# Later input segments and norm rows loaded behind the first weight tiles, and the convolution of two segments of layer 0 moved to VectorE

### Which function is being tuned?

```python
def causal_conv(x, w):
    S = x.shape[1]
    xp = jnp.pad(x, ((0, 0), (CONV_WIDTH - 1, 0), (0, 0)))
    y = w[0] * xp[:, 0:S]
    for j in range(1, CONV_WIDTH):
        y = y + w[j] * xp[:, j:j + S]
    return y
...
def hybrid_mixer(x, w_in, b_gate, w_conv, hn_g, w_pool, pool_scale, w_out):
    B, S, _ = x.shape
    u = x @ w_in
    qk = jax.nn.silu(causal_conv(u[..., OFF_Q:OFF_V], w_conv)).astype(jnp.float32)
...
    h = mlstm_chunkwise(q, k, v, i_pre, f_pre).reshape(B, S, N_MLSTM_HEADS, HEAD_DIM)
...
    y_p = multiscale_pool(u[..., OFF_P:D_IN], w_pool, pool_scale)
    return jnp.concatenate([y_m, y_p], axis=-1) @ w_out
...
def reference(x, w_in, b_gate, w_conv, hn_g, w_pool, pool_scale, w_out,
              ln1_g, ln1_b, w_ff1, w_ff2, ln2_g, ln2_b):
    for l in range(DEPTH):
        mix = hybrid_mixer(x, w_in[l], b_gate[l], w_conv[l], hn_g[l], w_pool[l], pool_scale[l], w_out[l])
        x = layer_norm(ALPHA * x + mix, ln1_g[l], ln1_b[l])
        x = layer_norm(ALPHA * x + squared_relu_mlp(x, w_ff1[l], w_ff2[l]), ln2_g[l], ln2_b[l])
    return x
```

### Which lines change?

x of segment 1 and the first norm rows are issued when v, the last of the first five tiles, has landed; x of segments 2 and 3 when the v products of segment 0 are done. The casts and transposes of segments 2 and 3 stand behind norm 1 of segment 0 in their stream. In segment 0 the four o products come ahead of the gates, and pool and gate steps stand later. The diagonal weights of segments 0 and 1 are made once and kept in the free half of H. VectorE convolves from the third segment of layer 0 on (DVE_FROM now counts segments). GpSimd makes its constants before the second tile is issued, and VectorE's casts of segment 0 no longer wait for them.

```diff
-DVE_FROM = 1
+DVE_FROM = 2
 ROWS_US = 7.0
 GT_AT = (1, 2, 4)
-X_AT = (6.0, 46.0, 56.0, 66.0)
+GT_FIRST = (3, 4, 6)
+X_AT = (6.0, 60.0, 105.0, 113.0)
 X_STEP = 2.6
-M_AT = (15.0, 20.0, 32.0, 38.0, 26.0)
+M_AT = (20.0, 26.5, 40.0, 46.5, 33.5)
...
-    add(("gate", 0), ("o", 0), ("o", 1), ("o", 2), ("o", 3), ("proj", 0), ("proj", 1), ("gt0", 0))
+    os = [("o", c) for c in range(4)]
+    add(*(os + [("gate", 0)] if first else [("gate", 0)] + os))
+    add(("proj", 0), ("proj", 1), ("gt0", 0))
     for t in range(8):
         if 0 < t < 7:
             add(("proj", t + 1))
-        if l < DVE_FROM:
+        if l * 4 + s < DVE_FROM:
             add(("conv", t))
         else:
             add(("dconv", t), ("silu", t))
-        if t in GT_AT:
-            add(("gt%d" % (GT_AT.index(t) + 1), 0))
-        if first and t % 2 == 0:
+        at = GT_FIRST if first else GT_AT
+        if t in at:
+            add(("gt%d" % (at.index(t) + 1), 0))
+        if first and t % 2 == 1:
             add(("pool", t // 2))
-        if first and t % 2 == 1:
-            add(("pmap", t // 2))
+            if t > 1:
+                add(("pmap", t // 2 - 1))
     add(("ktr", 0), ("v", 0), ("s", 0))
-    if not first:
-        add(("pool", 0))
+    add(("pmap", 3) if first else ("pool", 0))
...
     norm1, norm2, mixer, mlp = [], [], [], []
-    for s in range(NSEG):
+    order = [(l, s) for l in range(L) for s in range(NSEG)]
+    for s in (0, 1):
         norm1 += norm_stream(0, 0, s, False)
-    order = [(l, s) for l in range(L) for s in range(NSEG)]
     for l, s in order:
         mixer += mixer_stream(l, s)
         norm1 += norm_stream(1, l, s, False)
+        if (l, s) == (0, 0):
+            for later in (2, 3):
+                norm1 += norm_stream(0, 0, later, False)
...
+        def dg_of(g, t):
+
+            return H[:, t, SEG:2 * SEG].rearrange("p (a c) -> p a c", c=128) if g < 2 else DG[t % 2]
+
+        def dg_made(g, t):
+            return (t + 1, 8)[g] if g < 2 else (g - 1) * 8 + t + 1
...
+            def make_dg(g, t):
+                for j in range(4):
+                    c = (g // 4) * 32 + j * 8 + t
+                    ins = e.tensor_scalar(out=dg_of(g, t)[:, j, :], in0=IDENTB[:, :], scalar1=WCVT[:, c:c + 1], scalar2=None, op0=ALU.mult)
+                ins.then_inc(pool_dg, 1)
+
             fill_m(0)
             fill_gw(0)
-            fill_m(1)
-            fill_wp(0)
-            for nm in (4, 2, 3):
-                fill_m(nm)
-            nm = 5
             e.memset(ONESR[:], 1.0).then_inc(consts_made, 1)
             e.memset(NHALF[:], -0.5).then_inc(consts_made, 1)
             e.memset(ONESF, 1.0).then_inc(consts_made, 1)
@@ -707,9 +724,18 @@
                 e.affine_select(out=dst[:], in_=ONESF, pattern=[[1, 128]], compare_op=op, fill=0.0, base=0,
                                 channel_multiplier=-1).then_inc(consts_made, 1)
             q.wait_ge(consts_made, 22)
+            fill_m(1)
+            fill_wp(0)
+            for nm in (4, 2, 3):
+                fill_m(nm)
+            nm = 5
             for kind, l, s, i, b, banks, sq in steps:
                 g = l * 4 + s
-                if kind == "gate":
+                if (kind, g, i) == ("o", 0, 0):
+                    q.wait_ge(params_made, 3)
+                    for t in range(4):
+                        make_dg(0, t)
...
-                    if l < DVE_FROM:
-                        for j in range(4):
-                            c = l * 32 + j * 8 + t
-                            ins = e.tensor_scalar(out=DG[t % 2][:, j, :], in0=IDENTB[:, :], scalar1=WCVT[:, c:c + 1], scalar2=None, op0=ALU.mult)
-                        ins.then_inc(pool_dg, 1)
+                    if g == 0 and t < 4:
+                        make_dg(0, t + 4)
+                    elif 1 < g < DVE_FROM:
+                        make_dg(g, t)
...
-                    if g == 0:
-                        for xs in range(1, NSEG):
-                            load_x(xs)
-                        q.wait_ge(consts_made, 22)
-                        load_g(0)
-                        load_b(0)
+                elif (kind, g, i) == ("v", 0, 0):
+
+                    q.wait_ge(f_landed[m_slot(3)[1]], 16)
+                    load_x(1)
+                    q.wait_ge(consts_made, 22)
+                    load_g(0)
+                    load_b(0)
+                elif (kind, g, i) == ("outp", 0, 0):
+                    done(q, "v", 0, 0, 3)
+                    load_x(2)
+                    load_x(3)
...
+                    xb_in(q, l, s)
                     if kind == "o":
                         W, h = use_m(g, "o"), i
                         ps = bank(banks[0], act_o, g * 4 + i + 1)
@@ -887,10 +918,10 @@
                         ps = bank(banks[0], act_pb, g * 4 + i + 1)
                     else:
                         W, h = use_m(g, "q" if i < 4 else "k"), i % 4
-                        if l < DVE_FROM:
+                        if l * 4 + s < DVE_FROM:
                             ps = bank(banks[0], act_uq, g * 8 + i + 1)
                         else:
-                            ps = bank(banks[0], act_ca, g * 8 + i + 1 - 32 * DVE_FROM)
+                            ps = bank(banks[0], act_ca, g * 8 + i + 1 - 8 * DVE_FROM)
...
-                    q.wait_ge(pool_dg, g * 8 + i + 1)
+                    q.wait_ge(pool_dg, dg_made(g, i))
                     for j in range(4):
-                        ins = e.matmul(ps[:, :], lhsT=DG[i % 2][:, j, :], rhs=UQ[i % 2][:, j:j + 512], start=j == 0, stop=j == 3)
+                        ins = e.matmul(ps[:, :], lhsT=dg_of(g, i)[:, j, :], rhs=UQ[i % 2][:, j:j + 512], start=j == 0, stop=j == 3)
...
+                    if p:
+                        done(q, "conv", 0, 1, 7)
...
-            q.wait_ge(consts_made, 22)
             for kind, l, s, i, b, banks, sq in steps:
                 g = l * 4 + s
                 if kind == "cast0":
@@ -1170,12 +1204,15 @@
                         q.wait_ge(x0_landed[i], 16)
                     if n >= 2:
                         done(q, "tr0", 0, (n - 2) // 4, (n - 2) % 4)
+                    if s > 1:
+                        done(q, "tr1", 0, 0, 3)
                     e.tensor_copy(out=XH[n % 2][:, :], in_=XF[:, n, :]).then_inc(dve_xh0, 1)
-                elif kind == "gate" and s == 0:
-                    if g == 0:
+                elif (kind, g, i) == ("o", 0, 0):
+                        q.wait_ge(consts_made, 22)
                         q.wait_ge(params_made, 1)
```

More of the change, by code:

```diff
@@ L145, in parts @@
     if k == "o":
-        return [("ACT", 1.9 if i == 0 else 0.6, ["PE"], 1)]
+        return [("ACT", 1.9 if i == 0 else 0.6, ["PE"], 1)] + ([("POOL", 9.8, [], 0)] if (l, s, i) == (0, 0, 0) else [])
     if k == "gt0":
@@ L158, in parts @@
         return [("ACT", 0.7, ["PE"], 1)]
-    if k == "proj" and l >= DVE_FROM:
+    if k == "proj" and l * 4 + s >= DVE_FROM:
         last = [("dconv", l, s, i - 2, "DVE")] if i >= 2 else []
@@ L166, in parts @@
     if k == "proj":
-        return [("POOL", 2.9, [("conv", l, s, i - 2, "PE")] if i >= 2 else [], 0),
+        return [("POOL", 2.9 if l * 4 + s > 1 or ((l, s) == (0, 0) and i < 4) else 0.4, [("conv", l, s, i - 2, "PE")] if i >= 2 else [], 0),
                 ("ACT", 0.6, ["PE"] + ([("conv", l, s, i - 2, "PE")] if i >= 2 else []), 1), ("POOL", 0.25, ["ACT"], 0)]
@@ L196, in parts @@
         n = s * 4 + i - 2
-        return [("DVE", 1.1, [("tr0", 0, n // 4, n % 4, "PE")] if n >= 0 else [], 0)]
+        deps = [("tr0", 0, n // 4, n % 4, "PE")] if n >= 0 else []
+        return [("DVE", 1.1, deps + [("tr1", 0, 0, 3, "PE")] if s > 1 else deps, 0)]
     if k in ("tr0", "tr1", "tr2"):
@@ L207, in needs @@
     k, l, s, i = x.kind, x.l, x.s, x.i
-    if k == "gate":
+    if k in ("gate", "o"):
         return [("tr2", l - 1, s, 3, "ACT") if l else ("tr0", 0, s, 3, "ACT")]
@@ L218, in needs @@
     if k == "conv":
-        return [("proj", l, s, i, "ACT"), ("proj", l, s, i, "DG")]
+        dg = {0: ("o", 0, 0, 0, "POOL") if i < 4 else ("proj", 0, 0, i - 4, "POOL"), 1: ("proj", 0, 0, 3, "POOL")}
+        return [("proj", l, s, i, "ACT"), dg.get(l * 4 + s, ("proj", l, s, i, "DG"))]
     if k in ("ktr", "s"):
-        return [("conv" if l < DVE_FROM else "silu", l, s, 7, "ACT")]
+        return [("conv" if l * 4 + s < DVE_FROM else "silu", l, s, 7, "ACT")]
     if k == "oo":
@@ L303, in schedule @@
     free = dict.fromkeys(("PE", "ACT", "DVE", "POOL", "SP", "DMA"), 0.0)
+    free["DMA"] = M_AT[3]
     bank_free = [0.0] * 8
@@ L641, in uq_read @@
             pl, ps_ = (l, s) if i >= 2 else prior(l, s)
-            if pl < DVE_FROM:
+            if pl * 4 + ps_ < DVE_FROM:
                 done(q, "conv", pl, ps_, (i - 2) % 8)
             else:
-                q.wait_ge(dve_cv, 3 * ((pl * 4 + ps_) * 8 + (i - 2) % 8 - 32 * DVE_FROM) + 3)
+                q.wait_ge(dve_cv, 3 * ((pl * 4 + ps_) * 8 + (i - 2) % 8 - 8 * DVE_FROM) + 3)
         def prior(l, s):
```

(25 more changed lines are left out.)

### What does the profiler show before the change?

One profiled execution on the slowest core, in us unless ns is written; L12 is line 12 of the kernel. 1 busy time (PEld: TensorE's weight loads), 2 busy tenths in 40 slices (PEclk: granted clock), 3 DMA queues, 4 the chain that ended last, 5 costly groups with the idle time before them and its releaser, 6 DMA issues.

```text
span 2888.7 us, 48197 instructions; the slowest of 8 cores (2872.9 to 2888.7 us)
## 1 busy us (share of the span) xinstructions
PE 2801.5 (97%) x14770; PEld 1334.6 (46%) x14770; DVE 1849.1 (64%) x4174; ACT 1245.3 (43%) x2012; POOL 591.1 (20%) x1058
## 2 busy tenths in 40 slices
PE   6799999999999999999999999999999999999997
PEld 2444444444444444444444444444444444444443
DVE  2646564676666776767666776667766676667436
ACT  4444535363523645245452554425444254533111
POOL 4343314211111121211211121111111111111000
PEclk9999999999999999999999999999999999999999
DMA  9869898976666765755757566666666566566642
GB/s 205 111 87 155 122 138 131 142 120 95 97 97 103 111 95 88 107 92 98 108 84 113 89 100 100 97 107 97 92 104 98 100 95 105 89 103 107 113 73 73
DMA packets 283505, 306.28 MB, mean 106 GB/s; under 512 B 12120, under 2 KB 274936, under 8 KB 283256
## 3 DMA queue, kind: packets, MB, share of 16 engines
q0 software_dynamic: 272512, 269.04, 63.3%
q1 hardware_dynamic: 10496, 34.09, 4.2%
q10 hardware_dynamic: 248, 0.08, 0.0%
HBM read 563.56 MB, written 8.65 MB: 198 GB/s over the span
## 4 chain that ended last, share of the span: by engine, by line
PE 89%; DMA 5%; DVE 2%; issue 2%; ACT 1%; POOL 0%; another core or an unknown queue 0%; DVEq 0%; ACTq 0%; POOLq 0%; SPq 0%
PE PS L999 29%; PE PS L1009 29%; PE PS L895 14%; PE PS L982 7%; PE PS L937 3%; DMA MR<-w_in 3%; PE PS L991 2%; DMA FR<-w_ff 1%; PE PS L879 1%; DMA GW<-w_in 1%; PE PS L925 1%; PE PS L918 0%; PE PS L965 0%; PE PS L955 0%; PE PS L956 0%
## 5 line engine op out<-in xcount | busy, mean ns | idle before, releaser
L999 PE MATMUL PS<-XB,FR 128*128 128x512 bf16 x4096 | 919.0, 379 | 2.2 <-DMA FR<-w_ff 2.1
L1009 PE MATMUL PS<-FR,H 128*128 128x512 bf16 x4032 | 909.4, 380 | 6.7 <-DVE H L1377 2.8
L999 PEld LDWEIGHTS PS<-XB,FR 128*128 128x128 bf16 x4096 | 396.6, 98 | 464.8 <-issue 6.8
L1009 PEld LDWEIGHTS PS<-FR,H 128*128 128x128 bf16 x4032 | 389.4, 98 | 459.9 <-issue 15.3
L1149 ACT ACTIVATE H<-PS 128x512 bf16<-128x512 f32 x512 | 294.5, 595 | 465.4 <-PE PS L999 465.1
L895 PE MATMUL PS<-XB,MR 128*128 128x512 bf16 x1984 | 465.2, 383 | 10.6 <-DMA MR<-w_in 10.2
L1377 DVE TENSOR_TENSOR H<-H 128x512 bf16<-128x512 bf16 x388 | 165.0, 426 | 382.3 <-ACT H L1149 376.4
L1390 DVE TENSOR_TENSOR XF<-XF,PS 128x512 f32<-128x512 f32 x384 | 256.2, 684 | 139.9 <-PE PS L1009 139.0
L895 PEld LDWEIGHTS PS<-XB,MR 128*128 128x128 bf16 x1984 | 187.6, 98 | 225.2 <-issue 22.7
L1037 ACT ACTIVATE XH<-XF 128x1024 bf16<-128x1024 f32 x112 | 118.5, 1058 | 340.4 <-DVE XF L1371 339.7
L676 POOL DMA_DIRECT2D FR<-w_ff x143 | 129.2, 904 | 597.5 <-PE PS L999 293.2
(11 more groups left out here) (145 smaller groups left out, 2808.8 us busy)
## 6 DMA issues: line engine op xcount, KB each, us to landing
FR<-w_ff POOLq DMA_DIRECT2D x143, 1024.0 KB, 10.5
MR<-w_in POOLq DMA_DIRECT2D x77, 1024.0 KB, 10.2
MR<-w_out POOLq DMA_DIRECT2D x32, 1024.0 KB, 10.8
XF<-x SPq DMA_DIRECT2D x16, 512.0 KB, 16.1
LNG<-ln_g SPq DMA_DIRECT2D x16, 512.0 KB, 6.4
LNB<-ln_b SPq DMA_DIRECT2D x16, 512.0 KB, 8.1
y<-XF SPq DMA_DIRECT2D x16, 512.0 KB, 3.1
FR<-w_in POOLq DMA_DIRECT2D x3, 1024.0 KB, 50.7
```

Of the source, the lines that this page charges most:

```text
L999: ins = e.matmul(ps[:, :], lhsT=W[:, k, (j % 4) * 128:(j % 4 + 1) * 128], rhs=XB[:, k, tok], start=k == 0, stop=k == 7)
L1009: ins = e.matmul(ps[:, :], lhsT=H[:, j, p:p + 128], rhs=W[:, j, :], start=j == 0, stop=j == 7)
```

### How fast was the old version?

| | |
|---|---|
| median time | 2893.07 us |
| the profiled execution: time; span of its slowest core | 2890.5 us; 2888.7 us |
| TensorE matmul busy | 2801.5 us, 97% |
| VectorE busy | 1849.1 us, 64% |
| ScalarE busy | 1245.3 us, 43% |
| GpSimd busy | 591.1 us, 20% |
| VectorE, one multiply-add of the convolution (128 x 512) | 750 ns |
| VectorE busy from 180 to 300 us | 69.1 of 120 us |
| a weight tile, issue to landing, median of the MLP's | 10.5 us |

### What was expected?

TensorE, busy for 97% of the span, was taken to bound the kernel. 22 us from the front plus 12 us from the convolution minus 3 us given back made 31 us, so 2862 us, range 2846 to 2880 us.

### Faster or slower?

Slower: a run takes 0.52% more time than it did.

The kernel became slower: 2909.07 us median against 2892.18 us for the kernel before in the same measurement, ratio 1.0052 with an interval of 1.0039 to 1.0066. The profiled execution took 2909.07 us, its slowest core 2908.0 us.

A forecast was written before the change was run, and what follows sets the result against it.

The forecast's parts named there:

- the credit of 12 us for the convolution: Layer 0, two segments: 13.9 us of matmuls leave TensorE, 36 us go to VectorE, about 60% busy; 12 us credited.
- the gain side of the front: Stretches between 40 and 120 us: most time at the lower clock that goes with gaps should go, within about 22 us.
- The loads: forecast as 22 us gained: Front: moved x and norm loads no longer delay k and v; segment 0 ends near 100 us; about 22 us gained.
- The idle time that was to go: TensorE idle 20.4 of 60 us between 40 and 120 us; tile waits (6 us) and most pool-group waits should go.
- Given back: Front runs earlier into a DMA load near its limit; first tiles of segment 1 and MLP may wait 3 us more.
- The way to the other side: Loads and tiles collide around 70 to 110 us, VectorE's convolution delays segments 2 and 3: 2907 us; slower by over 2% 0.01.
- its 14 us: Extra cost in the slower case, beyond taking back the 31 us gain, giving 2907 us.

### Why was the prediction wrong?

The forecast was 2862 us, and 2909.07 us were measured: slower by 0.52% instead of faster by 1.1%.

**The main cause.** Convolving two segments of layer 0 on VectorE cost more than it saved. The later loads alone, with the whole convolution on TensorE, ran at 0.9946 of the kernel before (2884.1 us); the convolution's move alone at 1.0072 (2920.8 us). On cores at a like clock these are some 10 us gained and some 15 us lost. In the stretch from 180 to 720 us TensorE idled for 16.6 us of 540 us in the kernel before, 32.6 us in the kernel after, 15.7 us with the loads alone, and 36.7 us with the convolution's move alone.

**The step that failed: the credit of 12 us for the convolution (13.9 us leave TensorE, 36 us go to VectorE, which is about 60% busy).** The 13.9 us did leave: TensorE ran 14706 matmuls in the kernel after and 14770 before. But VectorE's free share was the wrong price, as it never got near full: 354.9 of 540 us, 66%. What counted is who waits behind the work. On TensorE a tile's convolution is 0.87 us between projection and silu. On VectorE it is a scaled copy by ScalarE, three dependent multiply-adds (2.46 us) and then the silu, for eight tiles in a row, and the transposes of k wait for the last of them. With VectorE convolving in the order that the planner makes when TensorE convolves, TensorE waited 7.6 us and 5.1 us for those last silus, 12.8 us in two waits, and 11.8 us for ScalarE's casts (XH), where it waited 6.6 us for them with the loads alone; the kernel took 2909.0 us. With two of three multiply-adds cut to 8 columns there, which leaves the convolution incomplete and takes 1.41 us a tile, the two waits fell to 6.9 us and the kernel took 2889.6 and 2892.4 us.

**The planner does not undo this.** Told of the slower chain, it puts 82 groups of eight MLP matmuls ahead of the gates of segment 3, where it put 74. That fills the wait for the silu and opens others: with this order and the convolution on TensorE, so without any of VectorE's extra work, the kernel took 2917.2 us, and TensorE waited 5.4 us for a tile of the MLP and 4.3 us for the transposed norm, as in the kernel after (5.4 and 4.2 us). With this order, cutting the multiply-adds brought the ratio from 1.0052 to 1.0040 only. Work and order do not add up: with the later loads in each, neither stands at 0.9946, the work alone at 1.0052, the order alone at 1.0082, both at 1.0052. Which of the displaced steps costs how much was not taken apart.

**The clock added to it.** Behind a wait the matmuls ran slowly. In the kernel after, eight matmuls at 387.06 us, behind a wait of 3.1 us for VectorE, took 3.57 us; the granted clock from 386 to 391 us was 0.52. Eight at 363.31 us, with no wait ahead of them and the full clock, ended after 1.89 us.

```profile
363.31 1.89 PE L926 MATMUL PS<-XB,MR 128*128 128x512 bf16 x8
...
387.06 3.57 PE L926 MATMUL PS<-XB,MR 128*128 128x512 bf16 x8 [3.14 <-DVE VP L1316]
```

The granted clock from 180 to 720 us was 0.97 in the kernel after and 1.00 with the loads alone. In the traces of these two cores that is 30.7 us at half the full clock, in stretches near 287, 369, 386, 454 and 605 us, against 3.4 us. Half of the difference, some 14 us, is an upper estimate of what TensorE lost by it, as it stood idle for part of those stretches; the added idle time was 17 us. The prediction counted the clock on the gain side of the front alone. The Trainium skill, "TensorE: Matmul & The Clock Gate", section "HAM oscillation — how this bites in real kernels", says that waits drop the clock and that the matmuls behind them then pay half of the slow time; the two rows agree, with 1.68 us of 3.57 us.

**The loads: forecast as 22 us gained, with segment 0 ending near 100 us.** Right in direction, too large. The loads alone gave 0.54% (0.35 to 0.74) by the ratio and some 10 us on cores at a like clock, and segment 0 ended at 117 us, not 100. The idle time that was to go stayed: TensorE idled for 30.7 us from 20 to 180 us, and for 30.4 us before. The waits for k, v and p in the MLP's ring (6.0 us) did go, and those of the pool group fell from 6.1 to 1.4 us; but the mixer's other tiles were waited for 6.7 us instead of 3.2 us, and the wait for ScalarE is new. Not seen was that the gate product, moved behind four o products, started at 28.8 us instead of 20.1 us. Its result goes through DRAM, and ScalarE, which takes its instructions in order, stood 9.8 us at the gates' exponential (2.4 us before) while projections waited to be copied. ScalarE's timeline in the kernel after:

```profile
34.36 0.60 ACT L1124 ACTIVATE UQ<-PS 128x512 bf16<-128x512 f32 x1 [1.13 <-PE PS L926]
44.77 1.28 ACT L1085 ACT_TABLE_LOAD   x1 [9.80 <-DMA GF<-gscr]
46.06 0.31 ACT L1085 ACTIVATE GF<-GF 16x128 f32<-16x128 f32 x1
```

TensorE waited 8.2 us at 49.42 us for it. Putting the gates ahead again ended segment 0 another 8 us earlier, but the next weight tile then made TensorE wait 9.7 us instead of 4.1 us, and the spans of cores at the same clock did not change (2883.6 and 2898.9 us against 2883.3 and 2899.9 us). An earlier end of segment 0 was thus not worth its length: the next tile sets the pace there.

**Given back: forecast as 3 us of waits for the first tiles of segment 1 and the MLP.** Of the right kind and not too small for segment 1: its first tile made TensorE wait 4.1 us on core 1 of the kernel after, 2.7 us with the loads alone and 3.2 us before, so at most 1 us more.

**The range.** The way to the other side that the prediction named, VectorE's convolution holding segments 2 and 3 back, at 2907 us, is what happened in its second half; the collision of loads and tiles from 70 to 110 us that it named with it did not cost the front its gain. That its price came within 2 us is luck: its 14 us were worked out from no row, and it let the loads gain nothing, where they gained some 10 us. It got no place in a range of 2846 to 2880 us, which rests on a convolution priced from VectorE's free share.

The Trainium skill, "Perfetto Trace Analysis", section "Identifying the Most-Contended Engine", says to use occupancy, the time spent executing, to find the bottleneck engine, and for VectorE takes it as a fair measure of how near the engine is to its limit. Here it was 66% with the convolution and 61% (329.6 of 540 us) with the loads alone, so by it VectorE is at its limit in neither, and the trace agrees; but it does not tell what the move costs.

### What carries over to other kernels?

Work that moves from the busiest engine to a freer one is priced by the length of the dependent chain that it makes and by who waits at the chain's end, not by the free share of the engine that takes it: here 13.9 us less on TensorE came with 16 to 20 us more of its idle time from 180 to 720 us. Where a planner orders the steps, a move also reorders everything around it; replaying the old order with the new work, and the new order with the old work, shows what each costs by itself. And a load or a product that is moved out of one wait should be followed to the next in-order queue behind it: the gate's trip through DRAM held ScalarE, and with that gone the next tile held TensorE.

### What did the runs show of the hardware?

The cost of a wait on TensorE was not the wait alone: 17 us more of idle time from 180 to 720 us came with 27 us more at half the clock (granted 0.97 against 1.00), which is up to 14 us lost by estimate. A weight tile on GpSimd's queue that was issued at 101.6 us, behind 4 MB of x issued from SyncE's queue at 81.2 us, was first used at 119.5 us, 18 us later, where the median from issue to landing was 10.2 us. TensorE stood waiting for it. That the load of x did this is not shown: on the same core of the kernel after the tile was issued at 109.3 us, as long behind the same load (89.1 us), and was first used 12 us later, at 121.6 us.
